# Mixers' loads and preparatory work placed one stage earlier; the last layer's expert choice and gather in two halves of heads

### What does this kernel compute?

```
def trunk_layer(x, cond, p, st, rows):
    ...
    h = layer_norm(x) * (1.0 + sc1) + sh1
    mix, new_st = token_mixers(h, p, st, rows)
    x = layer_norm(DEEPNORM_ALPHA * x + g1 * mix, p['ln1'])
    h = layer_norm(x) * (1.0 + sc2) + sh2
    ffn = peer_ffn(h, p['peer_wq'], p['peer_keys'], p['peer_u'], p['peer_v'])
    x = layer_norm(DEEPNORM_ALPHA * x + g2 * ffn, p['ln2'])

def token_mixers(h, p, st, rows):
    ...
    log_gamma = -jnp.exp(p['ret_decay'])
    out_ret = jax.nn.silu(g) * head_norm(y_f + flip_t(y_b), p['ret_gn'])
    ...
    bonus = jnp.sum(rh * to_heads(k) * p['rwkv_rk'], -1, keepdims=True) * vh
    gate = jax.nn.sigmoid(g_low) @ p['rwkv_g_up']
    out_rwkv = (head_norm(ys[0] + ys[1], p['rwkv_gn']) + bonus) * gate
    ...
    out_ml = jax.nn.sigmoid(o) * head_norm(h_f + flip_t(h_b), p['mlstm_gn'])
    mix = jnp.concatenate([out_ret, out_rwkv, out_ml], -1) @ p['w_out']

def peer_ffn(h, wq, keys, u, v):
    q = (x @ wq).reshape(ntok, 8, 2, 128)
    scores = einsum('nhpd,hpkd->nhpk', q, keys)
    sub_val, sub_idx = lax.top_k(scores, 16)
    cand = sub_val[:, :, 0, :, None] + sub_val[:, :, 1, None, :]
    top_val, top_pos = lax.top_k(cand.reshape(ntok, 8, 256), 16)
    expert = e1 * 128 + e2          # e1, e2: rows of sub_idx
    g = softmax(top_val)
    act = gelu(einsum('nd,nhkd->nhk', x, u[expert]))
    out = einsum('nhk,nhkd->nd', g * act, v[expert])
```

### Which lines change?

- The stage that loads and zeroes tiles for the RWKV scan is no longer one of its own: its loads, its two small operations and its memsets stand at the head of the scan's block, and each engine waits only for what it reads.
- `linear`'s seven loads are issued in the scan, behind the scan's own. The retention decays (`l_fret`, `l_wret`: 16 VectorE operations and 3 ScalarE ones) are formed in the scan, spread over its units.
- `mix_out`'s four small loads, its gates and `m_rk` are made in `linear`. In `mix_out` TensorE now does `heads(0)` ahead of the broadcast of the gain, and ScalarE squares the first tile's rows ahead of the copies of the gain and of the selected rows. The load of `w_out` stays where it was.
- In the last layer `queries_own`, `top_pairs` and `gathered` become one stage, `own_experts`. The score copies of heads 0 to 3 are VectorE's, those of heads 4 to 7 ScalarE's. The choice runs twice, for 4 heads each; after the first, GpSimd starts indirect DMAs of 64 rows (partitions 0 to 63) into all 14 buffers, after the second the same for partitions 64 to 127; tokens 14 to 87 are gathered as before, 128 rows at a time.

```diff
 def rwkv_scan(...):
+            @block.sync
+            def _(sp):
+                for to, given in loads:
+                    sp.dma_start(to, given).then_inc(ph.sem("loaded"), 16)
+                for to, given in later:
+                    sp.dma_start(to, given).then_inc(ph.sem("later_loaded"), 16)
...
+                pe.wait_ge(ph.sem("loaded"), 16 * len(loads))
+                pe.wait_ge(ph.sem("one_ready"), 1)
+                pe.wait_ge(ph.sem("low_ready"), 1)
                 for d in range(2):
                     z_round(0, d)
...
+                act.wait_ge(ph.sem("later_loaded"), 16 * len(later))
+                act.activation(L["rdec"][:], L["rdec"][:], ACT.Exp).then_inc(ph.sem("lg_ready"), 1)
                 for u in range(N):
...
+                act.wait_ge(ph.sem("dist_ready"), 1)
+                for part in (L["fret"], L["wret"]):
+                    act.activation(part[:], part[:], ACT.Exp).then_inc(ph.sem("w_ready"), 1)
                 for d in range(2):
                     keep_solution(N - 1, d)
...
+                def decays(i):
+                    d, h = i // 4, i % 4
+                    lg = L["rdec"][:, i:i + 1]
+                    ch.inc(dve.tensor_scalar(L["fret"][:, d, :, h], L["pos"][:, d, :], lg, None, ALU.mult))
+                    ch.inc(dve.scalar_tensor_tensor(L["wret"][:, d, h, :], L["dist"][:, d, :], lg, L["negm"][:, d, :], ALU.mult, ALU.add))
...
                     for d in range(2):
                         merge(u, d, 2)
+                    if u == 0:
+                        dve.wait_ge(ph.sem("lg_ready"), 1)
+                        ch(dve.tensor_scalar(L["rdec"][:], L["rdec"][:], -1.0, None, ALU.mult))
+                    for i in range(u, 8, N):
+                        decays(i)
                     ch.sync()
...
 def linear(...):
+        loads = [(M["gup"][:], D["g_up"][layer]), (M["gn"][:], row_bc(D["gn"], layer)), (M["ln"][:], row_bc(D["ln1"], layer)), (M["hsel"][:], D["c_hsel"])]
...
+                    if u < nt:
+                        gated_keys(u)
                     pool.wait_ge(S("num_ready"), u + 1)
...
-                pe.wait_ge(S("loaded"), 16 * len(loads))
...
-                act.wait_ge(S("loaded"), 16 * len(loads))
-                act.activation(rdec[:], rdec[:], ACT.Exp).then_inc(S("lg_ready"), 1)
+                act.activation(M["sil"][:], tokm[:, 0:nt, 768:1024], ACT.Silu).then_inc(S("sil_ready"), 1)
+                act.activation(M["og"][:], tokm[:, 0:nt, ML_O:ML_O + 256], ACT.Sigmoid).then_inc(S("og_ready"), 1)
                 keep_qk(0)
...
 def mix_out(...):
-                act.activation(W["sil"][:], tokm[:, 0:nt, 768:1024], ACT.Silu).then_inc(S("sil_ready"), 1)
-                act.activation(W["og"][:], tokm[:, 0:nt, ML_O:ML_O + 256], ACT.Sigmoid).then_inc(S("og_ready"), 1)
+                heads_root(0)
                 act.wait_ge(S("gb_made"), 1)
...
+                heads(0)
                 for k in range(KC):
                     mm = pe.matmul(PS[:, 4 + k // 4, ...], gcol[:, 0, k:k + 1].to_broadcast([P, P]), ident[:], start=True, stop=True)
                 mm.then_inc(S("gb_made"), 1)
-                pe.wait_ge(S("w_loaded"), 16 * len(loads))
-                heads(0)
...
-                dve.wait_ge(S("w_loaded"), 16 * len(loads))
                 first(0)
```

More of the change, by code:

```diff
@@ L177, in build @@
                 B["la_hist"], B["m_hist"] = mb("la_hist", [P, NT, 2, 4, HD + 1]), mb("m_hist", [P, NT, 2, 4])
-                rwkv(nc, D, layer, B, keep, PS, ident, ones, rows)
-                linear(nc, D, layer, B, keep, PS, ident, ones, rows)
-                mix_out(nc, D, layer, B, rows, gcol, PS, ident, ones, sel if last else None)
+                L = {n: mb("l_" + n, shape) for n, shape in (("cum", [P, 2, P]), ("negm", [P, 2, P]), ("dist", [P, 2, P]), ("pos", [P, 2, 3]), ("rdec", [P, 8]),
+                                                             ("first", [P, 2, 4, HD + 1]), ("m0", [P, 2, 4]), ("wret", [P, 2, 4, P]), ("fret", [P, 2, 3, 4]))}
+                rwkv(nc, D, layer, B, L, keep, PS, ident, ones, rows)
+                nt = OWN_TILES if last else NT
+                M = {n: mb("m_" + n, shape) for n, shape in (("gup", [P, 512]), ("gn", [P, 2, D_MODEL]), ("ln", [P, 2, D_MODEL]), ("hsel", [P, 2]),
+                                                             ("rk", [P, nt, 4, P]), ("sil", [P, nt, 256]), ("og", [P, nt, 256]))}
+                linear(nc, D, layer, B, L, M, nt, keep, PS, ident, ones, rows)
+                mix_out(nc, D, layer, B, M, rows, gcol, PS, ident, ones, sel if last else None)
             with ExitStack() as ex:
@@ L850, in side_rounds, with rwkv @@
     return {r: i for i, r in enumerate(order)}
-def rwkv(nc, D, layer, B, keep, PS, ident, ones, spare):
+def rwkv(nc, D, layer, B, L, keep, PS, ident, ones, spare):
     with ExitStack() as ctx:
@@ L867, in rwkv, with rwkv_scan @@
                  (W["lora"][HD:P], D["lora"][layer][HD:P]), (W["up"][0:HD], D["lora"][layer][0:HD]), (W["up"][HD:HD + 1], D["w0"][layer]), (W["state"][:], D["s_rwkv"][layer])]
[L868 to L894, removed]
+        later = [(L["cum"][:], D["c_cum"]), (L["negm"][:], D["c_negm"]), (L["dist"][:], D["c_dist"]), (L["pos"][:], D["c_pos"]), (L["rdec"][:], row_bc(D["ret_decay"], layer)),
+                 (L["first"][:], D["s_la"][layer]), (L["m0"][:].rearrange("p d h -> p (d h)"), row_bc(D["s_m"], layer))]
+        rwkv_scan(nc, B, W, L, loads, later, PS, ident, ones, keep, scan_units(layer), OWN_TILES if layer == DEPTH - 1 else NT)
+def rwkv_scan(nc, B, W, L, loads, later, PS, ident, ones, keep, units, out_tiles):
     chan, prm, kkn, Y, hist, state = B["chan"], B["prm"], B["kkn"], B["Y"], B["rwkv_hist"], W["state"]
@@ L901, in rwkv_scan @@
              "merge_ready zt_turned merge_act zt_ready merge_dve zs_kept side_made side_kept state_added state_done")
-    with Phase(nc, "dve_step hist_kept " + " ".join(f"{n}{d}" for n in names.split() for d in range(2))) as ph:
+    with Phase(nc, "loaded later_loaded one_ready low_ready rest_ready zeroed lg_ready dist_ready w_ready dve_step hist_kept " + " ".join(f"{n}{d}" for n in names.split() for d in range(2))) as ph:
         def S(name, d):
@@ L1327, in snapshot @@
                     pool.tensor_copy(hist[:, way, js, :], state[:, way, js, :]).then_inc(ph.sem("hist_kept"), 1)
+                pool.memset(W["low"][HD:HD + 1], 1.0).then_inc(ph.sem("one_ready"), 1)
+                zeroed = [W["s0"][0], W["s0"][1], Y, B["la_hist"], B["m_hist"]]
+                pool.wait_ge(ph.sem("one_ready"), 1)
+                for part in zeroed:
+                    pool.memset(part[:], 0.0).then_inc(ph.sem("zeroed"), 1)
+                pool.wait_ge(ph.sem("zeroed"), len(zeroed))
                 for u in range(N):
@@ L1517, in linear_units, with linear @@
     return [(j, 1, NT - 1 - j) for j in range(lone)] + [(j, d, (j - lone, NT - 1 - j)[d]) for j in range(lone, NT) for d in range(2)]
-def linear(nc, D, layer, B, keep, PS, ident, ones, x):
+def linear(nc, D, layer, B, L, M, nt, keep, PS, ident, ones, x):
     chan, tokm, gates, Y, hist, mhist = [B[n] for n in ("chan", "tokm", "gates", "Y", "la_hist", "m_hist")]
@@ L1533, in linear @@
         S = ph.sem
-        cum, negm, dist, pos = [ph.sb("l_" + n, s) for n, s in (("cum", [P, 2, P]), ("negm", [P, 2, P]), ("dist", [P, 2, P]), ("pos", [P, 2, 3]))]
-        rdec, wret, fret = ph.sb("l_rdec", [P, 8]), ph.sb("l_wret", [P, 2, 4, P]), ph.sb("l_fret", [P, 2, 3, 4])
-        first, m0, start = ph.sb("l_first", [P, 2, 4, H1]), ph.sb("l_m0", [P, 2, 4]), ph.sb("l_start", [P, 4, H1])
+        cum, negm, first, m0, wret, fret = [L[n] for n in ("cum", "negm", "first", "m0", "wret", "fret")]
+        start = ph.sb("l_start", [P, 4, H1])
         bt, c = ph.sb("l_bt", [P, 2, 2, NT, 4]), ph.sb("l_c", [P, 2, NT, 4])
@@ L1575, in _ @@
                 for to, given in loads:
-                    sp.dma_start(to, given).then_inc(S("loaded"), 16)
-                sp.wait_ge(S("loaded"), 16 * len(loads))
+                    sp.dma_start(to, given).then_inc(S("w_loaded"), 16)
+                sp.wait_ge(S("w_loaded"), 16 * len(loads))
                 for t in range(NT):
@@ L1865, in mix_out @@
         W = {n: ph.sb("m_" + n, s) for n, s in {
-            "wo": [P, KC, D_MODEL], "gup": [P, 512], "gn": [P, 2, D_MODEL], "ln": [P, 2, D_MODEL], "hsel": [P, 2],
-            "gb": [P, D_MODEL], "sq": [P, D_MODEL], "T": [P, KC, P],
-            "rk": [P, nt, 4, P], "sil": [P, nt, 256], "og": [P, nt, 256], "bon": [P, 8],
+            "wo": [P, KC, D_MODEL], "gb": [P, D_MODEL], "sq": [P, D_MODEL], "T": [P, KC, P],
+            "bon": [P, 8],
             "mean": [P, 16], "var": [P, 2, 16], "st": [P, 2, 6], "mv": [P, 2, 4]}.items()}
-        loads = [(W["gup"][:], D["g_up"][layer]), (W["gn"][:], row_bc(D["gn"], layer)), (W["ln"][:], row_bc(D["ln1"], layer)),
-                 (W["hsel"][:], D["c_hsel"])]
+        W |= M
         sq = W["sq"]
```

(57 more changed lines are left out.)

377 lines of the change are left out of this document (188 added, 189 removed).

### Where does the old version spend its time?

One profiled execution on the slowest core, in us unless ns is written; L12 is line 12 of the kernel. 1 busy time (PEld: TensorE's weight loads), 2 busy tenths in 40 slices (PEclk: granted clock), 3 DMA queues, 4 the chain that ended last, 5 costly groups with the idle time before them and its releaser, 6 DMA issues. The chain is left out here.

```text
span 3244.2 us, 55974 instructions; the slowest of 8 cores (3204.4 to 3244.2 us)
## 1 busy us (share of the span) xinstructions
PE 2800.3 (86%) x22564; PEld 2371.3 (73%) x22564; DVE 1917.2 (59%) x3915; ACT 1034.7 (32%) x1891; POOL 1039.1 (32%) x780
## 2 busy tenths in 40 slices
PE   5997999766998786999999999986997997546997
PEld 3896888653898776989888888973896886342443
DVE  4633554546398994777777777776523545345333
ACT  2333443221343352333333333332424432101111
POOL 2331001123666782333333333326331012004331
PEclk8998999768899898999999999996777997667998
DMA  6620000120454368999999999956610001236997
GB/s 206 241 92 20 3 3 3 35 98 13 151 157 143 143 234 283 305 302 303 298 312 298 305 304 300 301 191 241 234 53 20 3 3 35 97 118 215 338 337 269
DMA packets 178712, 568.30 MB, mean 175 GB/s; under 512 B 16406, under 2 KB 88214, under 8 KB 154136
## 3 DMA queue, kind: packets, MB, share of 16 engines
q1 hardware_dynamic: 128344, 336.12, 32.5%
q0 software_dynamic: 49536, 226.51, 19.9%
q10 hardware_dynamic: 576, 2.10, 0.2%
HBM read 527.94 MB, written 36.73 MB: 174 GB/s over the span
## 5 line engine op out<-in xcount | busy, mean ns | idle before, releaser
L2584 PE MATMUL PS<-hh,uh 128*128 128x384 f32 x768 | 260.1, 339 | 8.2 <-DVE ul L2669 8.1
L2738 POOL DMA_INDIRECT x_ring<-pu,x_index x128 | 164.6, 1286 | 308.8 <-DVE x_dot L2765 289.6
L2595 PE MATMUL PS<-vh,wh 128*128 128x512 f32 x768 | 239.1, 392 | 27.8 <-DVE wl L2696 27.8
L2584 PE MATMUL PS<-hh,ul 128*128 128x384 f32 x768 | 259.5, 338 | 0.0
L2584 PE MATMUL PS<-hl,uh 128*128 128x384 f32 x768 | 259.2, 337 | 0.0
L2738 POOL DMA_INDIRECT x_ring<-pv,x_index x128 | 151.9, 1187 | 318.2 <-DVE ffn L2771 281.2
L2676 DVE TENSOR_TENSOR vl<-v,vh 128x1024 fp32r<-128x1024 f32 x128 | 156.9, 1226 | 149.2 <-ACT vh L2621 135.2
L2595 PE MATMUL PS<-vh,wl 128*128 128x512 f32 x768 | 238.1, 391 | 0.0
L2595 PE MATMUL PS<-vl,wh 128*128 128x512 f32 x768 | 238.0, 391 | 0.0
L2846 DVE CUSTOM_DVE_ANT_0 x_ring<-x_ring,PS 128x1024 f32<-128x1024 f32 x88 | 107.5, 1222 | 164.8 <-DMA x_ring<-puv,x_index 162.2
L597 POOL TENSOR_TENSOR w_lo<-w_raw,w_hi 128x1024 fp32r<-128x1024 f32 (+2 forms) x44 | 132.1, 3003 | 217.3 <-ACT w_hi L668 217.3
(11 more groups left out here) (519 smaller groups left out, 7198.5 us busy)
## 6 DMA issues: line engine op xcount, KB each, us to landing
v<-pv SPq DMA_DIRECT2D x32, 2048.0 KB
u<-ut SPq DMA_DIRECT2D x96, 512.0 KB, 5.2
wts<-v SPq DMA_DIRECT2D x12, 2048.0 KB, 6.7
g<-wts SPq DMA_DIRECT2D x32, 768.0 KB
rows<-w_mod SPq DMA_DIRECT2D x22, 1024.0 KB, 6.9
w_raw<-w_ch SPq DMA_DIRECT2D x36, 512.0 KB, 4.7
wm<-w_mod SPq DMA_DIRECT2D x18, 1024.0 KB, 7.9
s_raw<-wq SPq DMA_DIRECT2D x32, 512.0 KB, 3.6
```

Source lines behind the costliest of these rows:

```text
L2584: mm = pe.matmul(PS[:, 6 + h % 2, 0:TD], wt[:, h % 2, k, :], x[:, k, 0:TD], start=(n == 0), stop=(n == 3 * KC - 1))
L2595: mm = pe.matmul(PS[:, 2 * o + c, :], wt[:, t % 2, toks], x[:, t % 2, c * 512:(c + 1) * 512], start=(t == 0 and n == 0), stop=(t == P - 1 ...
L2738: pool.indirect_dma_start(W["ring"][:, b, :], None, D["pu" if n < P else "pv"], where).then_inc(W["row_loaded"][b], 16)
```

### How fast was the old version?

| | before |
|---|---|
| time, median of 3 runs | 3243.31 us (3241.49 to 3251.97) |
| profiled execution, its own time | 3245.96 us |
| its span, slowest core | 3244.2 us |
| PE / PEld busy | 86% / 73% of the span |
| DVE / ACT / POOL busy | 59% / 32% / 32% |
| all cores' spans | 3204.4 to 3244.2 us |
| mean granted TensorE clock, by core | 0.905 to 0.918 |
| HBM read, of the profiled core | 527.94 MB |

### What happened to the run time?

The kernel now needs 1.3% less time.

| | before | after |
|---|---|---|
| time, median | 3243.23 us | 3205.76 us |
| ratio to before | | 0.9874 (0.9847 to 0.9901) |
| profiled execution's own time | 3245.96 us | 3204.95 us |
| its span, slowest core | 3244.2 us (core 3) | 3202.8 us (core 5) |
| spans of all cores | 3204.4 to 3244.2 us | 3168.3 to 3202.8 us |

The kernel is 1.3% faster, about 40 us (32 to 50 by the ratio's interval). The forecast was 77 us, 3166 us with a range from 3150 to 3188, so the direction was right and the size about double.

The account below looks back on a forecast made before the run. It took the changed stages as serial behind barriers, the last layer's choice bound by VectorE and its gather by DMA at 335 GB/s. Savings of 42 us in the mixers and 38 less 2 in the last layer gave 3166 us, range 3150 to 3188.

Parts of the forecast that it names:

- the last layer: Choice and gather of the last layer: 38 us saved, less 2 for TensorE's pace of 2.9 us a token.
- the rate of the half gathers: Last layer's gather: 14 half tokens, 7.3 MB, in early, at 335 GB/s 22 us less to load later.
- its way to a slower kernel: Slow 64-partition transfers, slowed VectorE choice, decays lengthening the scan, output stage waiting for its weight: 3255 us; slower 0.01.
- The choice in halves: Last layer: half choices of about 24 us, half gathers starting near 2906 and 2929, the second 16 us earlier than before.
- The mixers' output stages: Output stages: earlier loads save about 11 us in layer 0; with the square going first, 17 us in layer 1.
- Linear: Linear stages: lose the 4.0 us wait for loads and part of the decays, about 6 us a layer, 12 in all.
- The scan's entry: Start of the RWKV scan: first matmul some 2 us earlier without memsets and barrier, 4 us for two layers.
- The decays that moved into the scan: RWKV scan: decays and two exponents added there cost about 2 us.

### Why was the prediction too high?

**The main cause.** The prediction gave 77 us and the change gave about 40. The largest part of the difference is in the last layer, where it forecast 36 us, and the stretch from the normalised rows to the end of the gather's sum went only from 378.2 to 366.0 us, 12. The step that failed was the rate of the half gathers, the indirect DMAs of 64 rows: it put 7.3 MB, loaded early at the 335 GB/s of whole gathers, to the gather's credit, 22 us. Transfers to 64 neighbouring partitions moved 212 GB/s with the DMA engines busy all the time, and there are two sets of them. At 335 GB/s those 14.7 MB take 44 us, at 212 GB/s 69 us: 25 us given back, and 36 less 25 is 11. With the rows written to the even partitions and then to the odd ones, same transfers otherwise, they moved 361 to 365 GB/s, and the stretch fell to 353.4 us. And with the half gathers left out, so that nothing was loaded until both halves of the choice were done, the stretch took 367.1 us on cores 0 to 3, where it takes 368.1 with them. The early gathers' whole gain had gone into their slow rate. The prediction had named this rate, and a slower choice on VectorE beside such transfers, as part of its way to a slower kernel, and left both out of the sum.

By the Trainium skill, page "SBUF — State Buffer", section "Door 1: The DMA port swizzle", the DMA reaches SBUF through 16 ports, partitions 0 to 63 lie on eight of them and 64 to 127 on the other eight, for which it gives about 218 GB/s. The trace's 210 to 214 GB/s agree, and so do the 298 to 375 GB/s onto even and odd partitions, which by that mapping touch all 16.

**The choice in halves** was sized nearly right. The prediction had the second half's gathers start 16 us earlier than the one set of before. On the profiled cores the first gather went out 96.4 us after the last layer's normalised rows were there (2945.66 less 2849.3), and now the second half's goes out 84.0 us after them (2905.13 less 2821.1): 12.4 us. The forecast had the half choices at about 24 us each; they took 27.0 us (2853.6 to 2880.6) and 24.5 us. On cores 0 to 3 the second one takes up to 10 us more, with VectorE idle and, for most of the gaps, nothing that it waits for. In the changed kernel the slow transfers hide all that: a set of 7.3 MB takes 35 us at 212 GB/s, and the second set is issued 24.5 to 34.6 us behind the first.

**What even and odd partitions do not recover.** With the half gathers on even and odd partitions the stretch won back 12.6 of the 24 us that the last layer had stayed behind the forecast, which was 342 us. On cores 4 to 7 it took 349.0 us. Of these 7 us about 4 are the choice's 12.4 us in place of 16, and some 3, an estimate from the DMA shares between the halves (0.73 in 7 us, 0.51 in 3 us), are idle DMA engines. On cores 0 to 3 it took 355.2 us: there VectorE's stalls in the second choice come to light, and the DMA share on core 1 was 0.22 in the 14 us before the second set. The sum had none of these. TensorE is not the limit there: it was busy without a break from 2900 to 2960 us on core 5, catching up with rows that were in, and the DMA share stayed at 0.97 to 0.99.

**The mixers' output stages** were right. The prediction had 11 us in layer 0 and 17 in layer 1 from loads made earlier and the square put ahead of the selected rows (for layer 1 it read two waits of 8 us, which make 16). In layer 1 the first reduction now has an idle time of 2.8 us before it, at the barrier, and not of 11.1, and from the issue of the `w_out` load to the normalised rows the median went from 78.9 us to 63.0, though before that issue came 1.8 us later in the stage: 17.7 us. In layer 0 it went from 26.9 to 17.5 us up to the first matmul with `w_out`: 11.2 us with the same 1.8.

**Linear** was given 12 us for both layers, and brought 3: up to the issue of the `w_out` load it went from 100.6 to 99.8 us in layer 0 and from 82.4 to 76.5 in layer 1, and 1.8 us of each is that earlier issue. This term is the second step that failed. The waits and the decays did leave its chain: on the profiled core of layer 1 the first copy of the running maximum comes 15.2 us after the stage's start instead of 20.7. But the change also put GpSimd's product `m_rk` into the loop, and the prediction did not cost it, as GpSimd was idle there. Beside it two short VectorE operations of each unit take 1.20 and 1.13 us instead of 0.16 and 0.42, in four units of layer 0 and two of layer 1; that is 1.75 us a unit, 10.5 in all. With the product put back into the output stage the linear stages took 7.9 and 5.1 us less (part of that is a higher granted clock), and with what it costs there layer 0's linear and output stretch took 113.1 us instead of 117.1 and layer 1's 135.0 instead of 139.7: 8.7 us of the sum had been given back here.

By the Trainium skill, page "SBUF — State Buffer", section "Who interferes with whom", VectorE and GpSimd share a pair of SBUF ports under an exclusive lock, and a VectorE instruction with two inputs in SBUF contends with a GpSimd one that reads SBUF. The trace agrees: `l_den` and `l_sm` are both in SBUF, and the VectorE operation ends with GpSimd's, at 624.40 and 624.38 us.

**The scan's entry** was given 4 us, as the first matmul came behind memsets and a barrier and the loads alone would have let it start 2 us earlier in each layer. It brought nothing that shows: both layers' scans took as long as before within the cores' spread. The first matmul now comes 7.85 us after the stage's first VectorE operation, not 8.63, as the last of eight loads lands only then. And ScalarE's table load of 1.28 us, which began together with that matmul when a barrier stood before it, now waits for the matmul's result first, so that the first VectorE operation on the features comes 15.4 us after the start, where it was 15.0. The decays that moved into the scan cost no more than the spread.

**What stays open.** By which way VectorE is held on cores 0 to 3 in the second choice. It shows on these cores in the three traces of kernels that have half gathers under way then, and not in the one without them; instructions that come late behind the gathers would fit, but no run parts this from other causes. Open too is what sets the granted clock in layer 1's linear stage (0.68 and 0.69 on two cores of the changed kernel, the last one to end among them, and 0.74 to 0.79 on the others), which is worth 9.6 us on a core.

### What carries over to other kernels?

Loads split by partitions to start early should keep the rate of the whole: take every second partition rather than one half, and look at GB/s beside the DMA share, since engines that are busy all the time moved 212 or 361 GB/s here by the choice of partitions alone. An early start on the resource that bounds a stage is worth only what it moves at the full rate in time that was idle. Work moved onto an idle GpSimd is not free while VectorE works on short operations in a chain: here 2.3 us of it cost some 1.75 us of the chain for each unit. And where a run's cores differ in granted clock, compare a stage on all of them: the slowest core can hide what the others won.

### What was not expected of the hardware?

- 64-row indirect gathers of 8 KB rows moved 210 to 214 GB/s onto partitions 0 to 63 or 64 to 127, at a DMA share of 1.00 to 1.02, and 298 to 375 GB/s onto 64 even or odd partitions (361 and 365 on the core shown); whole ones moved 335 to 341 in the windows shown.
- A VectorE TENSOR_TENSOR on 128x4 took 1.20 us beside a GpSimd product that reads SBUF, 0.16 us alone. The RECIPROCAL behind it kept its 0.18 us, though it ran beside GpSimd's second product for most of them (624.44 to 624.62 us, the product from 624.46).
- With half gathers under way VectorE had gaps of 0.3 to 4.2 us with no wait behind most of them, 7 to 11 us in all on each of cores 0 to 3 and none over 0.3 us on cores 4 to 7, in three kernels; with whole gathers that start after the choice cores 0 to 3 had none.
- A ScalarE table load of 1.28 us began 0.03 us before the scan's first matmul when a barrier stood before both (2442.53 and 2442.56 us), and 1.31 us behind that matmul's start when its operation waited for the matmul's result (2434.69 and 2433.38).
